# A trunk with two mixtures of experts: the experts' outputs are added into a residual in DRAM by an indirect store

**Profiler page.** One profiled execution on the slowest core, in us unless ns is written; L12 is line 12 of the kernel. 1 busy time (PEld: TensorE's weight loads), 2 busy tenths in 40 slices (PEclk: granted clock), 3 DMA queues, 4 the chain that ended last, 5 costly groups with the idle time before them and its releaser, 6 DMA issues. The chain is left out here.

```text
span 2639.3 us, 34467 instructions
## 1 busy us (share of the span) xinstructions
PE 2333.8 (88%) x11464; PEld 1760.4 (67%) x11464; DVE 1881.3 (71%) x2461; ACT 1552.8 (59%) x2036; POOL 283.3 (11%) x260
## 2 busy tenths in 40 slices
PE   7899989569999999929999999998965999999991
PEld 5666658447777767627777777776854777777661
DVE  6775572668889888858556666556256889888884
ACT  5554460447777777725555565555043778777772
POOL 0000020012121111030000000002001122211102
PEclk9999999779999999959999999998977999999996
DMA  3013021469999999852000000002145999999995
GB/s 120 25 48 102 24 72 32 170 230 398 396 393 394 400 395 395 326 173 88 25 24 24 24 24 24 0 25 71 32 170 205 390 393 400 398 394 393 399 354 211
DMA packets 129501, 538.48 MB, mean 204 GB/s; under 512 B 23232, under 2 KB 52032, under 8 KB 80288
## 3 DMA queue, kind: packets, MB, share of 16 engines
q1 hardware_dynamic: 110496, 470.62, 47.0%
q0 software_dynamic: 18944, 67.12, 7.3%
HBM read 487.50 MB, written 50.20 MB: 204 GB/s over the span
## 5 line engine op out<-in xcount | busy, mean ns | idle before, releaser
L1501 DVE TENSOR_TENSOR m_lo_gate<-m_raw_gate,m_hi_gate 128x2048 fp32r<-128x2048 f32 x132 | 299.4, 2291 | 84.1 <-ACT m_hi_gate L1496 82.4
L1501 DVE TENSOR_TENSOR m_lo_up<-m_raw_up,m_hi_up 128x2048 fp32r<-128x2048 f32 x128 | 292.6, 2286 | 7.9 <-ACT m_hi_up L1496 7.9
L1496 ACT CAST m_hi_down<-m_raw_down 128x2048 fp32r<-128x2048 f32 x124 | 236.1, 1906 | 93.9 <-DMA m_raw_down<-in_moe_w_down_dram 58.4
L1501 DVE TENSOR_TENSOR m_lo_down<-m_raw_down,m_hi_down 128x2048 fp32r<-128x2048 f32 x124 | 280.6, 2285 | 15.1 <-ACT m_hi_down L1496 15.1
L1496 ACT CAST m_hi_gate<-m_raw_gate 128x2048 fp32r<-128x2048 f32 x132 | 248.0, 1906 | 34.5 <-DMA m_raw_gate<-in_moe_w_gate_dram 34.4
L1496 ACT CAST m_hi_up<-m_raw_up 128x2048 fp32r<-128x2048 f32 x128 | 244.4, 1911 | 23.6 <-DMA m_raw_up<-in_moe_w_up_dram 23.5
L1616 PE MATMUL m_G<-m_hi_gate,m_x_hi 128*96 128x512 f32 x512 | 206.6, 404 | 12.2 <-DVE m_x_lo L1726 11.5
L1616 PE MATMUL m_U<-m_hi_up,m_x_hi 128*96 128x512 f32 x512 | 205.2, 401 | 0.0
L1617 PE MATMUL m_G<-m_hi_gate,m_x_lo 128*96 128x512 f32 x512 | 204.8, 400 | 0.0
L1618 PE MATMUL m_G<-m_lo_gate,m_x_hi 128*96 128x512 f32 x512 | 202.9, 396 | 0.0
L1617 PE MATMUL m_U<-m_hi_up,m_x_lo 128*96 128x512 f32 x512 | 201.8, 394 | 0.0
(11 more groups left out here) (380 smaller groups left out, 4917.4 us busy)
## 6 DMA issues: line engine op xcount, KB each, us to landing
m_raw_gate<-in_moe_w_gate_dram SPq DMA_DIRECT2D x128, 1024.0 KB, 12.0
m_raw_up<-in_moe_w_up_dram SPq DMA_DIRECT2D x128, 1024.0 KB, 12.9
m_raw_down<-in_moe_w_down_dram SPq DMA_DIRECT2D x124, 1024.0 KB, 12.0
out_rows<-m_y POOLq DMA_DIRECT2D x64, 384.0 KB, 7.5
a1n_rows<-in_diff_w_qkv_dram SPq DMA_DIRECT2D x21, 512.0 KB, 5.3
out_rows<-a0n_gain SPq DMA_DIRECT2D x1, 8064.0 KB, 36.9
x_res<-in_x_dram SPq DMA_DIRECT2D x4, 1024.0 KB, 9.7
a0n_rows<-in_swa_w_o_dram SPq DMA_DIRECT2D x8, 512.0 KB, 3.4
```

The lines of the kernel that those rows point to most:

```text
L1496: act.copy(self.hi[w][:, cut], self.raw[w][:, cut]).then_inc(self.hi_done[w], 1)
L1501: eng.tensor_tensor(self.lo[w][:, cut], self.raw[w][:, cut], self.hi[w][:, cut].bitcast(F32), ALU.subtract)\
```

**Timings so far.**

- Time, median of 3 runs: 2632.75 us (2630.91 to 2641.88)
- Profiled execution: its time, its span: 2641.32 us, 2639.3 us
- PE (TensorE) busy: 2333.8 us, 88%
- DVE (VectorE) busy: 1881.3 us, 71%
- ACT (ScalarE) busy: 1552.8 us, 59%
- POOL (GpSimd) busy: 283.3 us, 11%
- HBM read, written: 487.50 MB, 50.20 MB

**Reference program.**

```python
for i in range(DEPTH):                                   # DEPTH = 2
    hn = rmsnorm(x, norm_mix[i])
    x = x + (windowed_gqa_attention if i == 0 else differential_attention)(hn, ...)
    x = x + hierarchical_moe(rmsnorm(x, norm_ffn[i]), ...)
return rmsnorm(x, final_norm)

def hierarchical_moe(h, ...):
    ...                                  # group, two experts of it, weights per token
    hid = jax.nn.silu(xb @ w_gate[e]) * (xb @ w_up[e])   # (1024, 512) each
    y = hid @ w_down[e]                                  # (512, 1024)
    out = zeros.at[slot_tok].add(y * slot_w[:, None])
```

**Change tried.** The residual also gets rows in DRAM (`x_rows`, 1024 and 96 more rows that nobody reads). Routing stores the eight tiles there. It makes two tables more, both by block and row: the token's weight, and the row of the residual that the output is added to; unused rows of a block go to the 96 extra rows. ScalarE's copy out of PSUM also multiplies by the weight. GpSimd's plain store becomes an indirect DMA that adds to the rows of `x_rows`, each after the one before has landed. The stages behind load plain tiles of `x_rows` in place of gathers and adds. In the first attention, the zeros for unused blocks of `out_rows` are gone, and the input is loaded in eight DMAs in place of four.

```diff
 class Loaded(Resident):
-            sp.dma_start(self.t.x[:, 2 * i:2 * i + 2, :], self.x_rows[2 * i * P:2 * (i + 1) * P, :]
-                         .rearrange("(a p) n -> p a n", p=P)).then_inc(loaded, 16)
+            sp.dma_start(self.t.x[:, i, :], self.x_rows[i * P:(i + 1) * P, :]).then_inc(loaded, 16)
...
-class Combined:
-    def gather(self, pool):
-        for m in range(2 * NT):
-            tt, c = divmod(m, 2)
-            if m >= bufs:
-                pool.wait_ge(self.added, m - bufs + 1)
-            pool.indirect_dma_start(out=self.buffers[m % bufs], out_offset=None, in_=self.out_rows,
-                                    in_offset=bass.IndirectOffsetOnAxis(self.t.out_slot[:, c * NT + tt:c * NT + tt + 1], 0))\
-                .then_inc(self.gathered[m % bufs], 16)
-    def add(self, dve, tt):
-        for c in range(TOP_K):
-            dve.scalar_tensor_tensor(out=self.t.x[:, tt, :], in0=self.buffers[m % bufs],
-                                     scalar=self.t.weight[:, c, tt:tt + 1], in1=self.t.x[:, tt, :],
-                                     op0=ALU.mult, op1=ALU.add).then_inc(self.added, 1)
...
 windowed_attention, @block.sync
-                spare_rows = t.dram[1].rearrange("(r c) n -> r c n", c=CAP)[EXPERTS:ROWS]
-                sp.dma_start(spare_rows.rearrange("r c n -> c r n"), zero_rows.unsqueeze(1)
-                             .broadcast_to((CAP, SPARE, D))).then_inc(spare_zeroed, 16)
...
 route, @block.sync
-                norm.sync_store(sp)
+                norm.sync_store(sp, lambda tt: sp.dma_start(moe.x_rows[tt * P:(tt + 1) * P, :], t.x[:, tt, :])
+                                .then_inc(x_stored, 16))
+                sp.dma_start(moe.x_rows[T:T + CAP, :], t.x[0:CAP, 0, :]).then_inc(x_stored, 16)
                 for w in range(1, 3):
                     for piece in range(2):
                         moe.load(sp, w, piece, 0)
                 norm.sync_stored(sp)
+                sp.wait_ge(x_stored, 16 * (NT + 1))
 route, @block.vector
-                own(tt_(row_hot[:, :, :], over_slots(row[:, :], CAP),
-                        count_up[:, :].unsqueeze(1).broadcast_to((P, 2 * NT, CAP)), ALU.is_equal))
-                for c in range(TOP_K):
-                    half = row_hot[:, c * NT:(c + 1) * NT, 0:COLS]
-                    own(tt_(half, half, token[:, :].unsqueeze(2).broadcast_to((P, NT, COLS)), ALU.mult))
+                owned, shared = row_hot[:, :, 0:COLS], row_hot[:, :, COLS:2 * COLS]
+                own(tt_(owned, over_slots(row[:, :], COLS),
+                        count_up[:, 0:COLS].unsqueeze(1).broadcast_to((P, 2 * NT, COLS)), ALU.is_equal))
+                own(tt_(shared, owned, over_slots(weight[:, :, :].rearrange("p c a -> p (c a)"), COLS), ALU.mult))
+                own(tt_(owned, owned, over_slots(token[:, :], COLS), ALU.mult))
-                own(dve.scalar_tensor_tensor(out=slot_of_row[:, :], in0=row[:, :], scalar=float(CAP), in1=place[:, :],
-                                             op0=ALU.mult, op1=ALU.add))
-                own(dve.tensor_copy(t.out_slot[:, :], slot_of_row[:, :]))
...
-                own(dve.tensor_copy(moe.table[:, :], L_ps[0:CAP, 0, 0:COLS]))
+                found = L_ps[0:CAP, 0, 0:COLS]
+                own(ts_(moe.table[:, :], found, -1.0, 0.0, ALU.add, ALU.max))
+                own(ts_(pad_row[:, :], found, 0.0, pad[0:CAP, :], ALU.is_equal, ALU.mult))
+                own(dve.scalar_tensor_tensor(out=moe.target[:, :], in0=found, scalar=-1.0, in1=pad_row[:, :],
+                                             op0=ALU.add, op1=ALU.add))
+                own(dve.tensor_copy(moe.share[:, :], L_ps[0:CAP, 0, COLS:2 * COLS]))
...
 differential_attention (Combined -> Loaded), @block.sync
+                norm.source.load(sp)
+                projections.load(sp, 0)
-                norm.source.complete(sp, 1)
-                projections.load(sp, 0)
-                norm.source.complete(sp, NT - 1)
-                for tt in range(NT):
-                    sp.dma_start(x_rows[tt * P:(tt + 1) * P, :], t.x[:, tt, :]).then_inc(x_stored, 16)
 @block.gpsimd
-                norm.source.gather(pool)
 @block.vector
-                dve.wait_ge(x_stored, 16 * NT)
...
 Experts.run
                     def store(b):
+                        wait_count(pool, y_added, 16 * b)
+                        pool.tensor_copy(goal[:, :], self.target[:, b:b + 1] if isinstance(b, int) else self.target[:, bass.ds(b, 1)])\
+                            .then_inc(aimed, 1)
                         pool.wait_ge(y_copied, b + 1)
-                        rows = self.out_rows.rearrange("(r c) n -> r c n", c=CAP)
-                        pool.dma_start(rows[b] if isinstance(b, int) else rows[bass.ds(b, 1)].rearrange("r c n -> (r c) n"),
-                                       y[:, :]).then_inc(y_stored, 16)
+                        wait_apart(pool, aimed, b + 1, aim_seen)
+                        pool.indirect_dma_start(out=self.x_rows, out_offset=bass.IndirectOffsetOnAxis(goal[:, :], 0), in_=y[:, :],
+                                                in_offset=None, compute_op=ALU.add).then_inc(y_added, 16)
...
                     def y_part(b):
                         act.wait_ge(down_done, 2 * b + 2)
-                        wait_count(act, y_stored, 16 * b)
-                        act.copy(y[:, :].rearrange("q (n m) -> q n m", n=2), Y[0:CAP, :, :]).then_inc(y_copied, 1)
+                        wait_count(act, y_added, 16 * b)
+                        share = self.share[:, b:b + 1] if isinstance(b, int) else self.share[:, bass.ds(b, 1)]
+                        act.activation(y[:, :].rearrange("q (n m) -> q n m", n=2), Y[0:CAP, :, :], ACT.Copy, scale=share)\
+                           .then_inc(y_copied, 1)
...
 final_norm (Combined -> Loaded)
+                source.load(sp)
-            @block.gpsimd
-            def _(pool):
-                source.gather(pool)
```

More of the change, by code:

```diff
@@ L112, in setup @@
     t.eps_col = keep(nc.sbuf_tensor("eps_col", [P, 1], F32))
-    t.weight = keep(nc.sbuf_tensor("choice_weight", [P, 2, NT], F32))
-    t.out_slot = keep(nc.sbuf_tensor("choice_slot", [P, 2 * NT], I32))
     made = t.sem("const_made")
@@ L132, in complete, with __init__ @@
         pass
-    def add(self, dve, tt):
-        pass
 class Loaded(Resident):
-    def __init__(self, t, x_rows):
+    def __init__(self, t, name, x_rows):
         self.t, self.x_rows = t, x_rows
-        self.loaded = [t.sem(f"x_loaded_{i}") for i in range(NT // 2)]
+        self.loaded = [t.sem(f"{name}_loaded_{i}") for i in range(NT)]
     def load(self, sp):
         for i, loaded in enumerate(self.loaded):
-            sp.dma_start(self.t.x[:, 2 * i:2 * i + 2, :], self.x_rows[2 * i * P:2 * (i + 1) * P, :]
-                         .rearrange("(a p) n -> p a n", p=P)).then_inc(loaded, 16)
+            sp.dma_start(self.t.x[:, i, :], self.x_rows[i * P:(i + 1) * P, :]).then_inc(loaded, 16)
     def complete(self, eng, tt):
-        eng.wait_ge(self.loaded[tt // 2], 16)
-class Combined:
[L157 to L160, removed]
-    def gather(self, pool):
-        bufs = len(self.buffers)
-        for m in range(2 * NT):
-            tt, c = divmod(m, 2)
-            if m >= bufs:
-                pool.wait_ge(self.added, m - bufs + 1)
-            pool.indirect_dma_start(out=self.buffers[m % bufs], out_offset=None, in_=self.out_rows,
-                                    in_offset=bass.IndirectOffsetOnAxis(self.t.out_slot[:, c * NT + tt:c * NT + tt + 1], 0))\
-                .then_inc(self.gathered[m % bufs], 16)
-    def add(self, dve, tt):
-        bufs = len(self.buffers)
-        for c in range(TOP_K):
[L175 to L178, removed]
-            dve.scalar_tensor_tensor(out=self.t.x[:, tt, :], in0=self.buffers[m % bufs],
-                                     scalar=self.t.weight[:, c, tt:tt + 1], in1=self.t.x[:, tt, :],
-                                     op0=ALU.mult, op1=ALU.add).then_inc(self.added, 1)
-    def complete(self, eng, tt):
-        eng.wait_ge(self.added, 2 * (tt + 1))
+        eng.wait_ge(self.loaded[tt], 16)
 class Norm:
@@ L230, in sync_load, with sync_store @@
         sp.dma_start(self.gain_b[:, :], self.gain.broadcast_to((P, D))).then_inc(self.gain_loaded, 16)
-    def sync_store(self, sp):
+    def sync_store(self, sp, beside):
         for tt in range(NT):
@@ L237, in sync_store @@
               .then_inc(self.rows_stored[tt % self.bufs], 16)
+            beside(tt)
     def sync_stored(self, sp):
@@ L265, in vector @@
     def vector(self, dve, meanwhile=()):
-        self.source.add(dve, 0)
         for tt in range(NT):
-            if tt + 1 < NT:
-                self.source.add(dve, tt + 1)
             dve.wait_ge(self.rms_ready, tt + 1)
@@ L459, in windowed_attention @@
         TB, O = TO[:, 0:2, :], TO[:, 2:4, :]
-        norm = Norm(t, "a0n", gain, sb, TO, Loaded(t, x_rows))
+        norm = Norm(t, "a0n", gain, sb, TO, Loaded(t, "a0x", x_rows))
```

(67 more changed lines are left out.)

**Outcome.** New time over old: 1.0082, so slower.

| | before | after |
|---|---|---|
| Time, median | 2633.24 us (2630.91 to 2641.88) | 2659.28 us (2656.90 to 2661.26) |
| Ratio to before, 95% interval | | 1.0082 [1.0065, 1.0099] |
| Span of the profiled execution | 2639.3 us | 2655.9 us |

The change makes the kernel slower by 0.65% to 0.99%, 17 to 26 us. The forecast was 2612 us, 21 us faster.

The account below looks back on a forecast made before the run. The prediction took TensorE to bound the expert stages, with the DMA close behind. Its terms, 13 + 16 - 2 - 6 = 21 us off 2632.75, gave 2612 us, range 2594 to 2655.

Parts of the forecast that it names:

- TensorE as the limit of the expert stages, with the DMA close behind: Expert stages: TensorE sets the pace, 17.6 us a block from 700 to 1000 us; DMA at 393 to 400 GB/s.
- The add must also read its target: Expert stages: 64 blocks of 0.39 MB, 64 us if all exposed; a tenth, 6 us, charged.
- strongest way to slower: Expert stages: DMA has no room, reading stretches every block by 1 us, 64 against 27 gained, 2670 us; slower 0.20.
- The add may take up to about 15 us before the next output copy has to wait: Expert stages: the add, going out about 2 us later, has up to about 15 us before the next block's output copy waits.
- The second attention gains 16 us: Norm of the second attention: loses most of 8 x 2.69 = 21.5 us of VectorE adds; 16 us taken.
- The last stage gains 13 us: End of the kernel: about 2.3 us a tile, set by loads and stores sharing the DMA; 8 x 1.7 = 13 us saved.
- its start hardly moves: Start of the last stage, 24.3 us behind the last expert work: hardly moves, a slower add against a faster load.
- Routing pays 2 us: Routing: about 2 us lost to the longer table work and the residual's stores.

**Why the prediction was wrong.**

The main cause of the measured outcome: the expert stages, 1186 of 2639 us, run on a DMA that has no room left for more, and by the time of its packets the indirect add takes 1.05 us more of all its 16 engines for each block than the plain store of the same 0.39 MB did. A block went from 17.86 us (17.61 in the first part of a stage) to 18.64 us, and the two stages together from 1185.7 to 1230.3 us, +44.6 us, more than the 31.9 us that the later stages gained; routing and the first attention added 4.0. With the add alone taken out, the indirect store, its waits and its rows kept, the first expert stage went back from 614.6 to 592.1 us. With a second plain store of 0.39 MB put into the kernel before, in place of the change, a block took the same 18.64 us.

Step by step:

- TensorE as the limit of the expert stages, with the DMA close behind: this is the step that failed. It was read from 0.2 us of idle time ahead of the blocks' first matmuls, and the 22.6 us that ScalarE waited for down weights in the same 300 us went without a price. The kernel before runs 17.61 us a block to about 790 us and 17.86 us after that. With 0.39 MB of weights less loaded in a block, the last columns of its down weights, it stays at 17.62 us throughout, so the later pace was the DMA's. Its rows also said so: between 800 and 1050 us ScalarE waited 50.4 us for weight loads, against 4.7 us between 610 and 786 us. The prediction's 17.6 us a block for 700 to 1000 us was 300 us over the number of blocks, a misreading: the seventeen stores from the one at 696.72 us to the one at 999.57 are 17.81 us apart in the mean, which lays the two paces together. An idle time of nearly zero ahead of the first matmuls hid the 0.24 us a block between them. TensorE's busy time hid them too: it is 249.8 of the 250 us from 800 to 1050 us with 1180 matmuls, and all 250 us with 1192 in the kernel with less weights.
- The add must also read its target, 64 us if all of it were exposed, of which a tenth, 6 us, was charged because TensorE didn't wait: the price was near (0.39 MB at 396 GB/s are 1.0 us a block, the add took 1.05), the exposure was wrong, 44.6 us in place of 6. It is less than 64 because the first three blocks of a stage or so lose next to nothing, the further ones up to about 790 us lose 1.03 us each (18.64 against 17.61) and the later ones 0.78, as the kernel before was slowed there already. The prediction's strongest way to slower, a DMA without room and 1 us for each of 64 blocks, for 2670 us, is the mechanism that the runs bear out, at a smaller size: 0.70 us a block in the mean.
- The add may take up to about 15 us before the next output copy has to wait: held. ScalarE waited for no add between 800 and 1050 us, and with the DMA relieved by 0.39 MB of weights, all adds in place, an add landed 12.5 us after its issue (median) and a block took 17.73 us, against 17.62 us with the plain store and as much less weights. So the chain of the adds, their rows, GpSimd's dearer issue and ScalarE's multiplication cost 0.11 us a block together where the DMA has room.
- The second attention gains 16 us: it gained 20.7. A tile's norm went from 5.82 us (1170.81 to 1176.63 us on VectorE) to 3.24 us (1183.70 to 1186.94), close to the two adds of 1.33 us each that are gone.
- The last stage gains 13 us, with loads and stores sharing the DMA as its pace, and its start hardly moves: it gained 11.2, the start held (25.02 us of idle time on VectorE, 24.30 before), and what set the pace was another thing, so that the near number is in part luck. VectorE's timeline of the last stage after:

```profile
2633.12 0.16 DVE L1403 RECIPROCAL f_rstd<-f_rms 128x1 f32<-128x1 f32 x1 [25.02 <-ACT f_rms L1396]
2641.85 1.28 DVE L1407 SCALAR_TENSOR_TENSOR f_rows<-x_res,f_rstd,f_gain 128x1024 f32<-128x1024 f32 x1 [8.56 <-DMA f_gain<-in_final_norm_dram]
...
2643.24 1.28 DVE L1407 SCALAR_TENSOR_TENSOR f_rows<-x_res,f_rstd,f_gain 128x1024 f32<-128x1024 f32 x1
```

  The gain vector is now loaded behind the eight tiles of the residual, and VectorE waits 8.56 us for it with the first tile at hand. From there the tiles follow 1.39 us apart, faster than the 2.3 us forecast. No run tried the gain ahead of the tiles.
- Routing pays 2 us: it paid 2.2, and the first attention, whose input now comes in eight loads, another 1.8, which wasn't forecast; no run took that apart.

So the gains were 31.9 us against 29 forecast, and where the DMA has room the change comes out near the forecast: with 0.39 MB of weights less in a block of either kernel, 2612.5 us with the change and 2630.7 without it, 18 us, from one run of each. The step that failed is the one on the expert stages: that TensorE, and not the DMA, sets their pace, so that new traffic there is nearly free.

What stays open: why an add costs 1.05 / 0.39 = 2.7 us per MB more than a plain store. The cost fits a second pass of the same bytes: counted twice, a block's 7.08 MB become 7.47 MB, or 401 GB/s at 18.64 us, beside 402 GB/s measured with the second plain store. But the profile counts no such reading: 479.11 MB read with the adds, and 485.79 MB without them in a run that had one block of 6.68 MB more to read, which is the same. So reading and arithmetic in the DMA weren't told apart.

The Trainium skill bears on two of these points. Its page "DMA: Bandwidth & Descriptors", section "Rules for kernel authors", says that an accumulating DMA reads its destination and writes it later. The price measured here, that of 0.39 MB more, fits this, though the counts of bytes don't show the reading. Its page "Perfetto Trace Analysis", section "Engine Utilization", says that on trn2 a core that is alone active may draw more than its share of 358 GB/s of HBM but is bounded by its 16 DMA engines, at about 435 GB/s in all. The trace agrees as far as it goes: from 800 to 1050 us the kernel before averages 396 GB/s, its slices of 6 us reach 427, and with the second store the average is 402. What holds the average below that bound, no run here shows.

**What to carry to other kernels.**

Before traffic is moved into a stage, read whether the DMA has room there: what the engines that take in the loads wait for, early and late in the loop, and the length of a block early and late, since data loaded ahead can hide a full DMA for the first blocks. The sum of the queues' shares doesn't tell: it was 101% to 102% with room and without. The moved GB/s tell only together with the rest: 379 where the DMA had room, 396 where it just hadn't, and 380 with the adds, where it had none. An idle time near zero on the engine that looks like the limit doesn't show that the DMA has room; two resources can both be full. The surest test here was to take 0.39 MB out of the stage, or to put 0.39 MB in, and to read the block. Price an accumulating store in such a stage as two plain ones: here 0.39 MB took a 17.86 us block to 18.64 us either way.

**What the runs showed of the hardware.**

- The profile counts the same bytes for an accumulating DMA as for the same indirect store without the add, so whatever it reads of its target is left out: the moved GB/s of the expert stages fell from 396 to 380 while no less was asked of the DMA. The queue's share of time shows the add's cost (12.5% to 17.6% for the same bytes a block), the bytes don't.
- The shares of the queues over 250 us added up to 101.0% and 102.2% in two kernels whose ScalarE waited for no load, and to 101.5% and 102.2% in two whose ScalarE waited 50 to 61 us for loads. Where the DMA had room, a MB of weights even took more of the 16 engines' packet time: 2.63 us, against 2.53, in the kernel with the plain store.
- An indirect store of 96 rows of 4 KB to scattered rows cost no more of the DMA than the plain, ordered store: 12.6% against 12.5% of the time over 250 us.
- The span of GpSimd's indirect issue was 1.4 us at the end of a stage and over 5 us early in it, for the same 96 rows; with 0.39 MB of weights less in a block it was 5.1 to 5.3 us for 30 of the 32 blocks of the first stage, and a block took 17.73 us.
